# Gated linear attention: masked scores placed between the state steps, the two directions' scores merged into one tile, the end of each head placed inside the next

### Which function is being tuned?

```python
def gla_chunked(q, k, v, log_a, s0, with_output):
...
    b = jnp.cumsum(la, axis=3)
    b_last = b[:, :, :, -1:, :]
    d_state = jnp.einsum('bhncd,bhnce->bhnde', k * jnp.exp(b_last - b), v)
    decay = jnp.exp(b_last[:, :, :, 0, :])

    def step(S, inp):
        dec, ds = inp
        return dec[..., None] * S + ds, S

    s_fin, s_prev = lax.scan(step, s0.astype(f32),
                             (jnp.moveaxis(decay, 2, 0), jnp.moveaxis(d_state, 2, 0)))
    if not with_output:
        return None, s_fin
    s_prev = jnp.moveaxis(s_prev, 0, 2)
    qd = q * jnp.exp(b)
    kd = k * jnp.exp(-b)
    tri = jnp.tril(jnp.ones((G_CHUNK, G_CHUNK), dtype=bool))
    att = jnp.where(tri, jnp.einsum('bhncd,bhnsd->bhncs', qd, kd), 0.0)
    o = (jnp.einsum('bhncs,bhnse->bhnce', att, v)
         + jnp.einsum('bhncd,bhnde->bhnce', qd, s_prev))
    return o.reshape(Bn, H, T, dv), s_fin
...
    def finish(o, g):                      # inside gla_mixer
        Bn, H, T, dv = o.shape
        o = rms_norm(o.transpose(0, 2, 1, 3), out_norm).reshape(Bn, T, H * dv)
        return o.astype(dt) * jax.nn.silu(g)
...
    oc_f, sc_f = gla_chunked(qc, kc, vc, lfc, s0, need_ctx)
    oc_b, sc_b = gla_chunked(flip(qc), flip(kc), flip(vc), flip(lbc), s0, need_ctx)
    ox_f, _ = gla_chunked(qx, kx, vx, lfx, sc_f, True)
    ox_b, _ = gla_chunked(flip(qx), flip(kx), flip(vx), flip(lbx), sc_b, True)
    ox = finish(ox_f + flip(ox_b), gx)
```

### Which lines change?

The scores are made inside the state loop, one block behind each state step, in the output accumulators instead of the state accumulators. Both directions end in one 128x128 tile per block: ScalarE copies the backward scores there, VectorE writes the forward scores over them where the causal mask is set, and multiplies by a constant that is 2 on the diagonal and 1 elsewhere; the tile now holds all 8 blocks, and one product with the values takes the place of two. The squares, their sums, the roots and the finish of a head are made while the next head's blocks run, and the root tile has one buffer instead of two. VectorE's preparation of the next head follows the state loop in one piece.

```diff
     parts["causal"] = s <= c
-    parts["anti"] = s >= c
+    parts["twice"] = 1.0 + (s == c)
     inv_cnt = np.zeros((P, 2, META))
...
         K2, K2T = sb("k_to_end", [P, 2, NB, 2, GC]), sb("k_to_end_t", [P, 2, NB, GDK])
-        AT = sb("att", [P, 2, 2, P])
-        rs = sb("root", [P, 2, 512])
+        AT = sb("att", [P, NX, P])
+        rs = sb("root", [P, 512])
         Z = ps("z", [P, 3, 512])
...
+            def att_from_late(h, p):
+
+                n = h * NX + p
+                eng.wait_ge(att_done, n + 1)
+                if h >= 1:
+                    eng.wait_ge(o_done, n - NX + 1)
+                eng.activation(AT[:, p, :], OPB[n % 2][:, P:2 * P], ACT.Copy).then_inc(att_low, 1)
+
             def squares(h, t):
...
                 eng.wait_ge(ss_done, 2 * h + t + 1)
-                if h >= 1:
-                    eng.wait_ge(out_done, 2 * h - 1 + t)
-                eng.activation(rs[:, t, :], Z[:, t, :], ACT.Ln, scale=1.0 / GDV, bias=E.eps[:]).then_inc(ms_ready, 1)
+                if 2 * h + t:
+                    eng.wait_ge(out_done, 2 * h + t)
+                eng.activation(rs[:], Z[:, t, :], ACT.Ln, scale=1.0 / GDV, bias=E.eps[:]).then_inc(ms_ready, 1)
                 eng.wait_ge(ms_ready, 2 * h + t + 1)
-                eng.activation(rs[:, t, :], rs[:, t, :], ACT.Exp, scale=-0.5).then_inc(rs_done, 1)
+                eng.activation(rs[:], rs[:], ACT.Exp, scale=-0.5).then_inc(rs_done, 1)
 
...
                     log1p(2 * h + 2)
-                    log1p(2 * h + 3)
+                for p in range(NX):
+                    att_from_late(h, p)
+                    if more and p == 4:
+                        log1p(2 * h + 3)
                 for p in range(NX):
...
                         exps(2 * h + 3)
-                    if p == 7:
-                        squares(h, 0)
+                    if h >= 1 and p in (1, 5):
+                        squares(h - 1, p // 4)
+                    if h >= 1 and p == 5:
+                        root(h - 1, 0)
                 if more:
...
                         copy_group(h + 1, i)
-                squares(h, 1)
-                root(h, 0)
-                root(h, 1)
+                if h >= 1:
+                    root(h - 1, 1)
+            for t in range(2):
+                squares(GH - 1, t)
+            for t in range(2):
+                root(GH - 1, t)
 
...
             chain(eng.memset(reset[:, 0:NT1:GC], 0.0))
-            chain(eng.memset(AT[:], 0.0))
 
...
                         ins.then_inc(state_done, 1)
-                    if n == 5 and h + 1 < GH:
+                    if n == 4 and h + 1 < GH:
                         log_sigmoid(2 * h + 2)
+                    if n >= 1:
+                        attend(h, n - 1)
 
             def attend(h, p):
+
                 n = h * NX + p
-                eng.wait_ge(att_done, n + 1)
-                if n >= 2:
-                    eng.wait_ge(o_done, n - 1)
-                eng.copy_predicated(AT[:, n % 2, :, :].rearrange("p d c -> p (d c)"),
-                                    col(E.con, CONST_AT, "causal", 0, 2 * P).bitcast(mybir.dt.int32),
-                                    AB[n % 2][:, 0:2 * P]).then_inc(att_ready, 1)
+                eng.wait_ge(att_low, n + 1)
+                chain(eng.copy_predicated(AT[:, p, :], col(E.con, CONST_AT, "causal").bitcast(mybir.dt.int32),
+                                          OPB[n % 2][:, 0:P]))
+                eng.tensor_tensor(AT[:, p, :], AT[:, p, :], col(E.con, CONST_AT, "twice"), ALU.mult).then_inc(att_ready, 1)
 
...
                     o = OX[:, h % 2, e, cols]
-                    ins = eng.scalar_tensor_tensor(o, o, col(E.par, PARAM_AT, "out_norm", e), rs[:, t, :], ALU.mult, ALU.mult)
+                    ins = eng.scalar_tensor_tensor(o, o, col(E.par, PARAM_AT, "out_norm", e), rs[:], ALU.mult, ALU.mult)
                 chain(ins)
...
                 states(h)
-                for p in range(NX):
-                    attend(h, p)
-                    if more and p == 0:
-                        sums(f)
-                    if more and p == 1:
-                        to_end(f)
-                        log_sigmoid(b)
-                    if more and p == 2:
-                        sums(b)
-                    if more and p == 3:
-                        to_end(b)
-                        keys(f)
-                    if more and p == 4:
-                        queries(f)
-                    if more and p == 5:
-                        keys(b)
-                    if h >= 1 and p in (6, 7):
-                        finish(h - 1, p - 6)
+                if more:
+                    sums(f)
+                    to_end(f)
+                    log_sigmoid(b)
+                    sums(b)
+                    keys(f)
+                    to_end(b)
+                    queries(f)
+                    keys(b)
+                if h >= 1:
+                    finish(h - 1, 0)
                 if more:
                     queries(b)
+                if h >= 1:
+                    finish(h - 1, 1)
             for t in range(2):
...
                     eng.wait_ge(z_read, g)
-                if d == 0 and h >= 2:
-                    eng.wait_ge(ms_ready, 2 * h - 2)
+                if d == 0 and h >= 3:
+                    eng.wait_ge(ms_ready, 2 * h - 4)
                 for t, (off, n) in enumerate(TILES1):
...
                 if p == 0:
-                    eng.wait_ge(state_done, 2 * NS * (h + 1))
                     eng.wait_ge(kq_done, 2 * (h + 1))
-                elif n >= 2:
+                if p < 2 and h >= 1:
+                    eng.wait_ge(o_copied, NX * h - 1 + p)
+                if p >= 2:
                     eng.wait_ge(att_ready, n - 1)
-                a = AB[n % 2]
+                a = OPB[n % 2]
                 for d in range(2):
...
                 n, s = h * NX + p, h % 2
-                eng.wait_ge(att_ready, n + 1)
-                if n >= 2:
+                if p == 0:
+                    eng.wait_ge(state_done, 2 * NS * (h + 1))
+                    eng.wait_ge(att_ready, NX * (h + 1))
+                if p >= 2:
                     eng.wait_ge(o_copied, n - 1)
...
                     acc, es = OPB[n % 2][:, P * e:P * e + P], slice(P * e, P * e + P)
-                    for d in range(2):
-                        eng.matmul(acc, v[:, s, p, es], AT[:, n % 2, d, :], start=d == 0, stop=False, skip_group_check=True)
+                    eng.matmul(acc, v[:, s, p, es], AT[:, p, :], start=True, stop=False, skip_group_check=True)
                     for d in range(2):
...
                 eng.wait_ge(sq_done, 2 * h + t + 1)
-                eng.wait_ge(z_read, min(2 * h + 4, 2 * GH))
+                eng.wait_ge(z_read, min(2 * h + 6, 2 * GH))
                 for e in range(2):
...
                 for n in range(NS):
-                    if more and n in (0, 8):
-                        z(2 * h + 2 + n // 8)
+                    if more and n in (0, 5):
+                        z(2 * h + 2 + n // 5)
                     for d in range(2):
                         state(h, n, d)
-                att(h, 0)
+                    if n < NX:
+                        att(h, n)
                 for p in range(NX):
-                    if p + 1 < NX:
-                        att(h, p + 1)
                     if more:
...
                     o(h, p)
+                    if h >= 1 and p in (3, 6):
+                        sum_squares(h - 1, p // 6)
                 if more:
...
                         group(h + 1, i)
-                sum_squares(h, 0)
-                sum_squares(h, 1)
+            for t in range(2):
+                sum_squares(GH - 1, t)
```

More of the change, by code:

```diff
@@ L122, in mask_constants @@
     return np.concatenate([np.eye(P), early, late], 1)
-CONST_WIDTHS = [("ident", P), ("ones", P), ("headones", P), ("rot", P), ("causal", P), ("anti", P), ("invcnt", 2 * META)]
+CONST_WIDTHS = [("ident", P), ("ones", P), ("headones", P), ("rot", P), ("causal", P), ("twice", P), ("invcnt", 2 * META)]
 ROUTE_WIDTHS = [("before", P), ("tile_end", 7), ("tile_at", 16), ("spare_off", 16), ("tile_no", 15), ("bound", NTILE + 1), ("column", P),
@@ L2151, in gla_phase @@
         (ones_set, base_in, qk_in, v_in, z_done, z_read, ln_done, cum_done, e_done, k2_done, kq_done, t_done,
-         t_copied, ds_done, state_done, att_done, att_ready, o_done, o_copied, sq_done, ss_done, ms_ready, rs_done,
+         t_copied, ds_done, state_done, att_done, att_low, att_ready, o_done, o_copied, sq_done, ss_done, ms_ready, rs_done,
          out_done, steps, asteps) = (sem(n) for n in (
              "ones_set", "base_loaded", "qk_loaded", "v_loaded", "z_done", "z_read", "ln_done", "cum_done", "exps_done",
-             "k_to_end_ready", "kq_done", "t_done", "t_copied", "ds_done", "state_done", "att_done", "att_ready",
+             "k_to_end_ready", "kq_done", "t_done", "t_copied", "ds_done", "state_done", "att_done", "att_low", "att_ready",
```

### What does the profiler show before the change?

How to read it: one execution, slowest core, us unless ns; L and a number is a source line. 1 busy time by engine, 2 the same in 40 slices (tenths; PEclk the granted TensorE clock), 3 DMA queues, 4 the chain that set the end, 5 groups by cost and what they waited for, 6 DMA issues and landing times. The chain is left out here.

```text
span 3344.6 us, 36026 instructions
## 1 busy us (share of the span) xinstructions
PE 2855.0 (85%) x13812; PEld 2232.3 (67%) x13812; DVE 1683.2 (50%) x2721; ACT 1231.2 (37%) x1968; POOL 171.2 (5%) x241
## 2 busy tenths in 40 slices
PE   5999997967776989996996999999979889579883
PEld 1767885636665868884664789987856567367672
DVE  3566545637776350013563355641144462668775
ACT  3544212435555231123342241111324411257776
POOL 0000000110000000000000000000000020011112
PEclk9999998989998999996888999999989999889996
DMA  5233533235302123222113223332353141379996
GB/s 220 93 124 117 177 135 92 72 98 163 89 18 78 53 69 135 86 84 77 43 59 113 99 71 99 128 101 88 107 162 87 54 151 45 136 285 373 367 376 238
DMA packets 144254, 431.57 MB, mean 129 GB/s; under 512 B 20002, under 2 KB 44322, under 8 KB 142804
## 3 DMA queue, kind: packets, MB, share of 16 engines
q1 hardware_dynamic: 100292, 265.08, 23.8%
q0 software_dynamic: 26512, 93.80, 8.1%
q10 hardware_dynamic: 17280, 70.39, 5.8%
HBM read 322.74 MB, written 106.47 MB: 128 GB/s over the span
## 5 line engine op out<-in xcount | busy, mean ns | idle before, releaser
L1089 PE MATMUL acc<-act_hi,w_hi 128*128 128x512 f32 (+3 forms) x2512 | 727.8, 379 | 90.6 <-DVE act_lo L848 44.8
L1089 PE MATMUL acc<-act_lo,w_hi 128*128 128x512 f32 (+3 forms) x2512 | 705.3, 370 | 0.0
L1089 PE MATMUL acc<-act_hi,w_lo 128*128 128x512 f32 (+3 forms) x2512 | 703.2, 369 | 0.0
L1089 PEld LDWEIGHTS acc<-act_hi,w_hi 128*128 128x128 f32 x2512 | 450.5, 190 | 201.0 <-DVE w_lo L753 59.3
L753 DVE TENSOR_TENSOR w_lo<-w_stage,w_hi 128x1024 fp32r<-128x1024 f32 x126 | 154.2, 1225 | 753.1 <-ACT w_hi L574 753.0
L1089 PEld LDWEIGHTS acc<-act_lo,w_hi 128*128 128x128 f32 x2512 | 449.7, 191 | 76.1
L1089 PEld LDWEIGHTS acc<-act_hi,w_lo 128*128 128x128 f32 x2512 | 448.7, 190 | 77.5
L574 ACT ACTIVATE w_hi<-w_stage 128x1024 fp32r<-128x1024 f32 x126 | 133.1, 1057 | 870.7 <-PE acc L1089 837.0
L2762 DVE TENSOR_TENSOR expert_lo<-expert_stage,expert_hi 128x1024 fp32r<-128x1024 f32 x186 | 226.2, 1224 | 80.8 <-ACT expert_hi L2699 78.9
L2699 ACT ACTIVATE expert_hi<-expert_stage 128x1024 fp32r<-128x1024 f32 x186 | 195.8, 1057 | 96.4 <-DMA expert_stage<-in_exp_w 50.5
L1908 DVE TENSOR_REDUCE max<-scores 128x1 f32<-128x256 f32 (+6 forms) x256 | 117.2, 484 | 147.6 <-PE scores L2049 146.8
(11 more groups left out here) (405 smaller groups left out, 4118.3 us busy)
## 6 DMA issues: line engine op xcount, KB each, us to landing
expert_stage<-in_exp_w SPq DMA_DIRECT2D x186, 512.0 KB, 6.3
w_stage<-in_w_in SPq DMA_DIRECT2D x43, 512.0 KB, 4.3
rope<-out_stage ACTq DMA_DIRECT2D x26, 640.0 KB, 3.6
proj<-out_stage ACTq DMA_DIRECT2D x26, 640.0 KB, 5.2
slots_out<-residual POOLq DMA_DIRECT2D x31, 512.0 KB, 6.8
w_stage<-in_ab_w_in SPq DMA_DIRECT2D x26, 512.0 KB, 4.8
w_stage<-in_gla_w_in SPq DMA_DIRECT2D x25, 512.0 KB, 5.0
residual<-in_adaln_w POOLq DMA_DIRECT2D x24, 512.0 KB, 4.0
```

The lines of the kernel that those rows point to most:

```text
L1089: mmi = eng.matmul(a[:, t, 0:n], lhs[:, j.w % 2, kb:kb + P], rhs[:, c0 + k, off:off + n], start=first, stop=last)
```

### What were the times without the change?

| | us |
|---|---|
| median of 3 executions | 3344.08 (3339.97 to 3348.1) |
| the profiled execution | 3346.64 |
| its span | 3344.6 |
| PE busy in the span | 2855.0 (85%) |
| DVE busy | 1683.2 (50%) |
| ACT busy | 1231.2 (37%) |
| POOL busy | 171.2 (5%) |

### What did the forecast say?

It took VectorE and TensorE alternating to pace the state stage, and TensorE's products and scores without waits the output stage. Head terms -7 - 5 + 8 gave about -4 us, so 3340 us, range 3329 to 3351.

### What happened to the run time?

Change in run time: +0.84%.

| | us |
|---|---|
| before, median of 9 executions on the chips of this comparison | 3347.99 (3339.97 to 3351.99) |
| after, median of 9 executions | 3374.34 (3356.68 to 3386.3) |
| ratio after / before, 95% interval | 1.0084 (1.0067 to 1.0101) |
| the profiled execution after, and its span | 3386.3, 3384.4 |
| PE busy, DVE busy, ACT busy | 2860.8, 1687.8, 1239.5 |

The kernel is 26 us slower. The profiled execution is at the slow end of its range, so its trace shows about 12 us more than the median, and lengths read from it are long by some of that. From the first state copy to the end of the last finish the GLA heads took 241.6 us before and 275.4 us after. The 33.8 us between them are the difference of the profiled spans but for 6 us, which lie ahead of and behind these stretches.

What follows compares the result with a forecast made beforehand.

Steps and rivals of the forecast that it cites:

- the price of these waits: Gate loads and root waits at heads' ends: 5 us more in the last head; heads 1 and 2 still 2 to 3 us less.
- A state step of 2.1 us, so that the state stage grows by about 6.5 us less 4 us: State loop: scores of 1.25 us enter a 1.27 us step, 0.32 us hidden; growth 8 x 0.8, less first score and mask.
- 7 us less in the first head: Head 0: it has no earlier head to finish, so it was estimated 7 us shorter.
- A new wait for the gate, yet 2 to 3 us less in each of heads 1 and 2: Later heads: gate load waits for sums of squares, 5.3 us from issue to first use; still 2 to 3 us less each.
- 8 us more in the last head: Last head: two serial gate loads and second roots behind finishes, 5 us; state stage, net of shorter output stage, 3 to 4.
- If the gate waits make heads 1 and 2 longer than before, about 3351 us: Strongest opposing case: heads 1 and 2 each 3 us longer, sum -7 + 6 + 8; slower was given chance 0.19.

### Why was the prediction wrong?

The forecast was 3340 us, about 4 us less than before, in a range of 3329 to 3351 us; the changed kernel took 3374.34 us, 26 us more than the kernel before.

The main cause of the measured outcome is the placement of each head's end inside the next head while the squares share the gate's tile and the root has one buffer. With the squares and roots given tiles of their own, so that the gate loads a head early and no root waits for a finish, the same kernel took 3348.14 us, 1.0008 (0.9991 to 1.0024) of the kernel before, instead of 1.0084. With the ends put back behind each head's last block, and two root buffers, it took 3350.56 us, 1.0021. How the 25 us divide between the shared gate tile and the single root tile was not tried.

The step of the prediction that failed is the price of these waits: 5 us in the last head, and in heads 1 and 2 so little that each should still come out 2 to 3 us shorter. Tiles of their own for squares and roots took 10.1 and 5.5 us out of heads 1 and 2 (71.2 to 61.1, 70.3 to 64.8 us) and 18.9 us out of the last one (72.0 to 53.1 us). These are lengths in two profiled executions, which lie 36.5 us apart where the medians lie 26 us apart, so they are somewhat too large. The second term that was mis-sized is the state step. The terms, one by one:

- **A state step of 2.1 us, so that the state stage grows by about 6.5 us less 4 us.** The mechanism was right: TensorE's two increments and four score products set the step. The size holds only at TensorE's full clock of 2.4 GHz, where the step took 2.22 us. In six of the eight such steps of each of the first three heads, TensorE ran at 1.2 GHz for all or most of the step; at that clock throughout, it took 3.97 us. The stage up to the first output product grew by 11.5 us in head 0 (21.8 to 33.3 us), not by 2.5.
- **7 us less in the first head.** It was 0.9 us less, by that stage alone: the rest of the head, from the first output product on, went from 41 to 28.5 us, a little better than the forecast implies. With full-row products in place of z in both kernels (z: the products with 17 contraction rows that give the next head's gate logits), so that the state stages ran at full clock, the first head was 4.9 us shorter than in the old schedule.
- **A new wait for the gate, yet 2 to 3 us less in each of heads 1 and 2.** The wait was named before it was seen and measured 9.55 and 9.21 us. The heads became 5.9 and 10.6 us longer. In head 1 the part after the first output product was 38.1 us, against 42.8 us in the old kernel and 32.6 us with own tiles; the state stage was 33.1 us against 22.4 us. With full-row products in both kernels these heads were still 5.5 and 8.1 us longer than the old ones: full rows took 11.1 and 10.8 us out of the new heads and 10.7 and 8.3 us out of the old. So the half clock is not what set the new heads behind the old ones.
- **8 us more in the last head: 5 us of loads and roots in series, 3 to 4 us net of a longer state stage and a shorter output stage.** It was 18.0 us (72.0 against 54.0 us). The net of the two stages was smaller than foretold: from the first state copy to the end of the last output product it is 38.2 us against 36.5 us, 1.7 more, though the state stage alone grew by 9.6 us (23.4 against 13.8 us). The chain behind the last output product is the one foretold, two gate loads in series and a root behind each first finish, but it was under-sized: 33.8 us against 17.5 us, 16.4 more and not 5. In it the last sums of squares ran at half clock behind 12.45 us of TensorE's idle time, 3.78 us each instead of 1.98. With own tiles this chain took 17.1 us.
- **If the gate waits make heads 1 and 2 longer than before, about 3351 us.** That was the right direction and the right place, with too small a price: 3 us a head, where they became 5.9 and 10.6 us longer. With the ends as before and the scores moved, the cost was 0.21%; with the scores in the output loop and the ends moved, 0.36%; with both, 0.84%. That the two parts make each other dearer is not shown: each figure is uncertain by about 0.15%, and the 0.27% by which the last exceeds the sum of the others is at the edge of that. A link by the clock (the late finish holds up TensorE for 5.11 us, the next z takes 4.60 us at half clock and the state steps behind it start at half clock) does not account for the loss: in the head before, the steps behind a z of 2.41 us started at half clock too, and with full-row products, where those steps ran at full clock, the two schedules stayed 26.5 us apart.

The Trainium skill, TensorE: Matmul & The Clock Gate, Part 1, says that the array runs at half rate by default and that activity releases it. The two levels that the Trainium skill gives there, 1.2 and 2.4 GHz, agree with the granted clocks of 0.50 in the stretch named next and of 1.00 in the state stages with full-row products. The trace adds that busy in the sense of the profile is not enough: after the second z TensorE was at work without a gap from 1603.95 to 1615.86 us, at half clock.

### What carries over to other kernels?

Before the end of one unit is moved into the next, list every tile that it shares with something loaded or written later: a buffer lent for "free" at the end of a head becomes a DMA wait in the middle of the next one, and a serial chain in the last. Work that is moved into the gaps of a loop paced by another engine must be priced at both clocks of TensorE, since a score group of 1.25 us at full clock and 2.10 us at half was here put into steps with 0.32 us of idle time. And a gain in a shorter last stage is only a gain if nothing that starts late ends the phase.

### What did the runs show of the hardware?

A group of products with 17 contraction rows (z) was followed by TensorE's half clock in both kernels, though the engine went straight on with full-row products: in the changed kernel the second z of head 1 took 3.35 us (2.41 us at full clock), and the state steps behind it ran at 3.97 us. In place of it, a group of the same output sizes with 128 rows of other data took 2.42 us and left the clock at full. The half clock did not last equally long each time: behind the second z it was three steps in each of the first three heads of the changed kernel, but one step of 3.70 us in head 1 with the ends put back. Timeline of TensorE, the changed kernel with these 128-row groups, second z of head 0:

```profile
1593.07 2.42 PE L2468 MATMUL z<-consts 128*128 128x512 f32 x6 [0.82 <-DVE log_decay L2309]
1595.32 1.03 PE L2476 MATMUL state_att<-v,k_to_end_t 128*128 128x256 f32 x4
...
1597.43 1.13 PE L2476 MATMUL state_att<-v,k_to_end_t 128*128 128x256 f32 x4
```

From the first to the second state increment here a step takes 2.11 us. With all eight groups of z in the phase replaced in this way, the kernel before took 3322.85 us, 22 to 24 us less, and the changed one 3349.39 us, 20 to 25 us less, about as much as the change lost. Whether it is the rows or the data was not separated.

Idle time was followed by the half clock as well, whatever the rows. In the same kernel, behind the wait for the late finish, the group with 128 rows took 4.60 us, but the state steps behind it were back at full clock from the second increment on:

```profile
1688.79 4.60 PE L2468 MATMUL z<-consts 128*128 128x512 f32 x6 [5.13 <-ACT root L2256]
1693.18 1.68 PE L2476 MATMUL state_att<-v,k_to_end_t 128*128 128x256 f32 x4
...
1695.95 1.13 PE L2476 MATMUL state_att<-v,k_to_end_t 128*128 128x256 f32 x4
```

And in the last head of the changed kernel, which has no z, the first three steps took 3.97, 3.97 and 3.83 us behind 4.99 us of idle time.
